# Opening of a two-layer encoder trunk: identity made first, x rows turned on landing, first two weight pieces split by quarters

## The edit

- POOL: ident's memset and the two memsets of eps come first, then the select of ident after a wait on a counter of its own, `ident_set`; the others follow. Waits on `const_pool` are renumbered (10 and 18; ScalarE's first waits for the two eps alone).
- TensorE: waits for ident only; six plain matmuls of the identity stand ahead of the first x rows in place of eight turns, none ahead of the second. The last group of four turns of x moves into the first product, behind k 0 and 1.
- Gate 0 and up 0 are both split in quarters of two k each, on ScalarE and VectorE, in an order written out by hand together with the four groups of x; TensorE waits for each quarter.
- The first product runs tokens 0 for k 0 to 3, tokens 1 for k 0 to 3, both for k 4 and 5, both for k 6 and 7.

```diff
 @block.gpsimd
-            pool.memset(ident[:, :], 0.0).then_inc(const_pool, 1)
+            pool.memset(ident[:, :], 0.0).then_inc(ident_set, 1)
+            pool.memset(eps[:, 0:1], LN_EPS).then_inc(const_pool, 1)
+            pool.memset(eps[:, 1:2], RMS_EPS).then_inc(const_pool, 1)
+            pool.wait_ge(ident_set, 1)
+            pool.affine_select(out=ident[:, :], in_=ident[:, :], compare_op=ALU.not_equal, fill=1.0, base=0,
+                               pattern=[[-1, P]], channel_multiplier=1).then_inc(ident_set, 1)
             pool.memset(mask[:, :], 0.0).then_inc(const_pool, 1)
...
-            pool.wait_ge(const_pool, 11)
-            pool.affine_select(out=ident[:, :], in_=ident[:, :], compare_op=ALU.not_equal, fill=1.0, base=0,
-                               pattern=[[-1, P]], channel_multiplier=1).then_inc(const_pool, 1)
+            pool.wait_ge(const_pool, 10)
 @block.scalar
-            act.wait_ge(const_pool, 11)
+            act.wait_ge(const_pool, 2)
...
+            def quarter_in(n, k):
+                A.activation(whi[quarter(n, k)], raw[quarter(n, k)], ACT.Copy)\
+                    .then_inc(hi_done if k == 3 else quarter_hi, 1)
+            x_hi(0)
+            act.wait_ge(half_loaded, 16)
+            quarter_in(0, 0)
+            quarter_in(0, 1)
+            x_hi(1)
+            x_hi(2)
             act.wait_ge(raw_loaded[0], 16)
-            A.activation(whi[:, 0, 4 * PC:], raw[:, 0, 4 * PC:], ACT.Copy).then_inc(hi_done, 1)
+            quarter_in(0, 2)
+            x_hi(3)
+            quarter_in(0, 3)
+            act.wait_ge(raw_loaded[1], 16)
+            for k in range(4):
+                quarter_in(1, k)
...
-                if L == 0:
-                    split_hi(1)
 @block.vector
+            x_lo(0)
+            quarter_rest(0, 0)
+            quarter_rest(0, 1)
+            x_lo(1)
+            x_lo(2)
+            quarter_rest(0, 2)
+            x_lo(3)
+            quarter_rest(0, 3)
+            for k in range(4):
+                quarter_rest(1, k)
...
-                if L == 0:
-                    split_lo(1)
 @block.tensor
-            pe.wait_ge(const_pool, 14)
-            for t in range(TT):
-                for _ in range(8):
-                    turn(bank[2][:, 0:P], ident[:, :])
-                pe.wait_ge(x_loaded[t], 16)
...
+            pe.wait_ge(ident_set, 2)
+            for _ in range(6):
+                T.matmul(bank[2][:, 0:P], ident[:, :], ident[:, :], start=True, stop=True)
+            pe.wait_ge(x_loaded[0], 16)
+            turn_x(0, 0)
+            turn_x(0, 1)
+            pe.wait_ge(x_loaded[1], 16)
+            turn_x(1, 0)
...
                     if L == 0 and f == 0:
-                        rows(g, 0, TOK_BANKS[0][0], range(0, 4))
-                        rows_ready(1)
+                        pe.wait_ge(x_in_lo, 1)
+                        rows(g, 0, TOK_BANKS[0][0], range(0, 2))
+                        turn_x(1, 1)
+                        rows(g, 0, TOK_BANKS[0][0], range(2, 4))
+                        pe.wait_ge(x_in_lo, 3)
                         rows(g, 1, TOK_BANKS[1][0], range(0, 4))
-                        rows(g, 0, TOK_BANKS[0][0], range(4, KD)).then_inc(ly.tok_ready, 1)
-                        rows(g, 1, TOK_BANKS[1][0], range(4, KD)).then_inc(pieces_used, 1)
+                        rows(g, 0, TOK_BANKS[0][0], range(4, 6))
+                        pe.wait_ge(x_in_lo, 4)
+                        rows(g, 1, TOK_BANKS[1][0], range(4, 6))
+                        rows(g, 0, TOK_BANKS[0][0], range(6, KD)).then_inc(ly.tok_ready, 1)
+                        rows(g, 1, TOK_BANKS[1][0], range(6, KD)).then_inc(pieces_used, 1)
                         rows(u, 0, TOK_BANKS[0][1]).then_inc(ly.tok_ready, 1)
```

More of the change, by code:

```diff
@@ L255, in trunk @@
         const_pool = sem("const_pool")
+        ident_set = sem("ident_set")
+        quarter_hi = sem("quarter_hi")
+        quarter_lo = sem("quarter_lo")
         const_vec = sem("const_vec")
@@ L369, in trunk, with quarter, x_rows @@
                       (1, 3): 10, (2, 2): 11, (2, 3): 12}
+        def quarter(n, k):
+            return (slice(None), n, slice(2 * k * PC, (2 * k + 2) * PC))
+        def x_rows(e):
+            return (slice(None), slice(4 * (e % 2), 4 * (e % 2) + 4), slice((e // 2) * P, (e // 2 + 1) * P))
         block = ctx.enter_context(nc.Block())
@@ L422, in some_params @@
                     if todo and L == 0:
-                        sp.wait_ge(const_pool, 11)
+                        sp.wait_ge(const_pool, 10)
                     for dst, src in todo[:n]:
@@ L509, in _ @@
             pool.memset(qT[:, :, :], 1.0).then_inc(const_pool, 1)
-            pool.wait_ge(const_pool, 20)
+            pool.wait_ge(const_pool, 18)
             for L in range(DEPTH):
@@ L684, in split_hi, with x_hi @@
                 A.activation(body(whi, n), body(raw, n), ACT.Copy).then_inc(hi_done, 1)
-            act.wait_ge(const_pool, 11)
+            act.wait_ge(const_pool, 2)
             A.activation(std[:, 0:1], eps[:, 0:1], ACT.Silu).then_inc(table_loaded, 1)
-            for e in range(4):
+            def x_hi(e):
                 act.wait_ge(x0_transposed, e + 1)
[L691 to L696, removed]
-            act.wait_ge(raw_loaded[0], 16)
-            A.activation(whi[:, 0, 4 * PC:], raw[:, 0, 4 * PC:], ACT.Copy).then_inc(hi_done, 1)
+                A.activation(xT_hi[x_rows(e)], bank[X_BANKS[e]][:, :].rearrange("p (a n) -> p a n", a=4), ACT.Copy)\
+                    .then_inc(x_in_hi, 1)
+            def quarter_in(n, k):
[7 more added lines that the diff above has]
+            x_hi(2)
+            act.wait_ge(raw_loaded[0], 16)
+            quarter_in(0, 2)
[4 more added lines that the diff above has]
+                quarter_in(1, k)
             for L in range(DEPTH):
@@ L1058, in _ @@
             V = nc.vector
-            vec.wait_ge(const_pool, 11)
+            vec.wait_ge(const_pool, 10)
             V.tensor_scalar(gbit[:, :], gidx[:, :], 4, 1, ALU.logical_shift_right, ALU.bitwise_and).then_inc(const_vec, 1)
@@ L1064, in _, with x_lo, quarter_rest @@
             V.tensor_scalar(oddg[:, 0:1], oddg[:, 1:2], -1.0, 1.0, ALU.mult, ALU.add).then_inc(const_vec, 1)
-            for e in range(4):
+            def x_lo(e):
                 vec.wait_ge(x_in_hi, e + 1)
[L1067 to L1077, removed]
+                V.tensor_tensor(xT_lo[x_rows(e)], bank[X_BANKS[e]][:, :].rearrange("p (a n) -> p a n", a=4),
+                                xT_hi[x_rows(e)].bitcast(F32), ALU.subtract).then_inc(x_in_lo, 1)
+            def quarter_rest(n, k):
+                if k == 3:
+                    vec.wait_ge(hi_done, n + 1)
+                else:
+                    vec.wait_ge(quarter_hi, 3 * n + k + 1)
+                V.tensor_tensor(wlo[quarter(n, k)], raw[quarter(n, k)], whi[quarter(n, k)].bitcast(F32),
+                                ALU.subtract).then_inc(lo_done if k == 3 else quarter_lo, 1)
+            x_lo(0)
[8 more added lines that the diff above has]
+                quarter_rest(1, k)
             def split_lo(n):
@@ L1630, in turn, with turn_x @@
                 return T.transpose(dst, src, ident[:, :])
-            pe.wait_ge(const_pool, 14)
-            for t in range(TT):
-                for _ in range(8):
-                    turn(bank[2][:, 0:P], ident[:, :])
-                pe.wait_ge(x_loaded[t], 16)
[L1638 to L1641, removed]
+            def turn_x(t, b):
+                for k in range(4):
+                    ins = turn(bank[X_BANKS[2 * t + b]][:, k * P:(k + 1) * P], xtok[:, t, (4 * b + k) * P:(4 * b + k + 1) * P])
+                ins.then_inc(x0_transposed, 1)
+            pe.wait_ge(ident_set, 2)
[6 more added lines that the diff above has]
+            turn_x(1, 0)
             for L in range(DEPTH):
@@ L1663, in rows @@
                 def rows(n, t, bnk, part=range(KD)):
-                    if n:
+                    if n > 1:
                         pe.wait_ge(lo_done, n + 1)
@@ L1669, in rows @@
                     for k in part:
[L1670 to L1673, removed]
+                        if n < 2 and k in (0, 2, 4):
+                            pe.wait_ge(quarter_lo, 3 * n + k // 2 + 1)
+                        elif n < 2 and k == 6:
+                            pe.wait_ge(lo_done, n + 1)
                         ins = mm3(bank[bnk][:, 0:PC], xT_hi[:, k, tok], xT_lo[:, k, tok], hi[:, k, :], lo[:, k, :],
```

7 lines of the change are left out of this document (2 added, 5 removed).

## The program it belongs to

```
x = LN(alpha*x + 0.5 * (silu(x @ w_gate) * (x @ w_up)) @ w_down)      # FFN 1, width 2816
x = LN(alpha*x + concat(RMS(RG-LRU), RMS(attention), RMS(S5+GLU)) @ w_out)
x = LN(alpha*x + 0.5 * (silu(x @ w_gate) * (x @ w_up)) @ w_down)      # FFN 2
```

## The kernel as it stood

| | |
|---|---|
| median of 3 runs | 981.78 us (980.98 to 982.47) |
| the profiled execution: first to last instruction | 979.9 us |
| TensorE matmuls | 961.2 us busy, 98% of the span |
| TensorE weight loads | 844.4 us, 86% |
| VectorE / ScalarE / GpSimd | 69% / 54% / 26% |
| DMA | 175.47 MB, mean 179 GB/s |

### One profiled run, no edit

How to read it: one execution, slowest core, us unless ns; L and a number is a source line. 1 busy time by engine, 2 the same in 40 slices (tenths; PEclk the granted TensorE clock), 3 DMA queues, 4 the chain that set the end, 5 groups by cost and what they waited for, 6 DMA issues and landing times.

```text
span 979.9 us, 13867 instructions
## 1 busy us (share of the span) xinstructions
PE 961.2 (98%) x5622; PEld 844.4 (86%) x5622; DVE 672.0 (69%) x809; ACT 528.3 (54%) x653; POOL 254.3 (26%) x370
## 2 busy tenths in 40 slices
PE   8999999999999999999999999999999999999997
PEld 7888888899988888888888888888999798888885
DVE  5587656777888665656777776668598876565656
ACT  4464545548973454545446454563789445454551
POOL 3019997010331000000030599910012310000000
PEclk9999999999999999999999999999999999999999
DMA  9756555374245665565496555554722576565541
GB/s 327 219 190 196 179 195 185 111 222 158 75 148 177 209 195 192 182 204 175 159 270 200 174 194 193 174 181 152 204 87 87 164 233 199 178 197 189 184 160 43
DMA packets 140143, 175.47 MB, mean 179 GB/s; under 512 B 11216, under 2 KB 124464, under 8 KB 140080
## 3 DMA queue, kind: packets, MB, share of 16 engines
q1 hardware_dynamic: 138352, 168.30, 54.0%
q0 software_dynamic: 1728, 6.29, 1.9%
HBM read 173.51 MB, written 1.05 MB: 178 GB/s over the span
## 4 chain that ended last, share of the span: by engine, by line
PE 81%; DVE 8%; ACT 6%; issue 2%; SPq 1%; DMA 1%; POOL 0%; DVEq 0%; POOLq 0%
PE bank L1656 29%; PE bank L1659 15%; PE bank L1625 11%; PE bank L1626 11%; PE bank L1627 10%; PE bank L1630 2%; SPq L426 1%; ACT whi L684 1%; DVE wlo L1081 1%; DVE xtok L1301 1%; ACT u L883 1%; DVE xn L1329 1%; DVE xn L1335 1%; DVE bn L1320 1%; PE bank L1909 1%
## 5 line engine op out<-in xcount | busy, mean ns | idle before, releaser
L1081 DVE TENSOR_TENSOR wlo<-raw,whi 128x2048 fp32r<-128x2048 f32 (+1 forms) x157 | 363.7, 2324 | 112.5 <-ACT whi L684 111.8
L1656 PE MATMUL bank<-xT,whi 128*128 128x512 f32 x1280 | 320.1, 392 | 1.8 <-DVE par L1222 1.7
L684 ACT ACTIVATE whi<-raw 128x2048 fp32r<-128x2048 f32 (+1 forms) x157 | 297.2, 1896 | 12.5 <-DMA raw<-in_ffn_w_up 7.1
L1656 PEld LDWEIGHTS bank<-xT,whi 128*128 128x128 f32 x1280 | 232.1, 189 | 45.0 <-DVE par L1222 1.9
L1659 PEld LDWEIGHTS bank<-xT,wlo 128*128 128x128 f32 x1280 | 174.6, 190 | 12.5
L1659 PE MATMUL bank<-xT,wlo 128*128 128x256 f32 x1280 | 178.5, 282 | 0.0
L1625 PE MATMUL bank<-whi,act_hi 128*128 128x512 f32 x376 | 148.6, 395 | 0.0
L1626 PE MATMUL bank<-wlo,act_hi 128*128 128x512 f32 x376 | 146.8, 390 | 0.0
L1627 PE MATMUL bank<-whi,act_lo 128*128 128x512 f32 x376 | 146.6, 390 | 0.0
L733 ACT ACTIVATE gs<-bank 128x512 f32<-128x512 f32 x40 | 23.9, 596 | 155.0 <-PE bank L1659 154.9
L528 POOL TENSOR_SCALAR xtok<-xn 128x1024 f32<-128x1024 f32 x10 | 15.2, 1522 | 301.7 <-DVE xn L1335 301.7
(11 more groups left out here) (314 smaller groups left out, 1228.0 us busy)
## 6 DMA issues: line engine op xcount, KB each, us to landing
raw<-in_ffn_w_up SPq DMA_DIRECT2D x44, 1024.0 KB, 5.3
raw<-in_ffn_w_down SPq DMA_DIRECT2D x44, 1024.0 KB, 5.0
raw<-in_ffn_w_gate SPq DMA_DIRECT2D x43, 1024.0 KB, 5.3
raw<-in_w_in SPq DMA_DIRECT2D x8, 1024.0 KB, 5.4
raw<-in_w_out SPq DMA_DIRECT2D x8, 1024.0 KB, 5.1
raw<-in_w_in SPq DMA_DIRECT2D x12, 512.0 KB, 5.5
raw<-in_w_in SPq DMA_DIRECT2D x4, 780.0 KB, 4.4
lngb<-in_ln_g POOLq DMA_DIRECT2D x6, 512.0 KB, 4.1
```

The source lines that it names most:

```text
L684: A.activation(body(whi, n), body(raw, n), ACT.Copy).then_inc(hi_done, 1)
L1081: V.tensor_tensor(body(wlo, n), body(raw, n), body(whi, n).bitcast(F32), ALU.subtract).then_inc(lo_done, 1)
L1656: T.matmul(bank[bnk + ft][:, :], hi[:, k, c], xT[:, k, :, :].rearrange("p a n -> p (a n)"), start=k == 0, stop=False)
```

## A guess before measuring

TensorE, busy 98% of the span, was taken as the bound, with waits at its start and on par (line 1656). The 2.4 us gained in the opening is given back at par: no change, 981.8 us, range 979.8 to 983.5.

## Timing with the edit

Run time stayed within half a per cent, up by 0.19%.

| | executions | median us | lowest to highest | mean granted clock 0.996 or less |
|---|---|---|---|---|
| before, runs of this comparison | 20 | 980.65 | 979.67 to 982.93 | not listed |
| after | 20 | 982.40 | 980.98 to 984.75 | 15 of 20 |
| before, runs beside the first four experiments | 35 | 980.72 | 979.47 to 983.58 | 8 of 35 |

The ratio of after to before is 1.0019, with a 95% interval of 1.0013 to 1.0025: slower by 1.8 us, just inside the 0.2% that the prediction called no change, and inside its range. The 981.78 us that stood ahead of the prediction was the median of three; with twenty it is 980.65. Every execution whose span is listed took 1.7 to 1.8 us more than its span; by that the profiled execution of before, with its 979.9, took about 981.6 and was one of the slower ones.

What follows compares the result with a forecast made beforehand.

Steps and rivals of the forecast that it cites:

- no change: Whole run: gain 2.4 us, given back 2.4, 981.8 us, with or without part of (d); chance 0.60.
- The opening: Start to line 1656: TensorE gets there 2.4 us earlier, 2.0 from the start and 0.4 from stops.
- the six fillers: Plain identity matmuls ahead of the first x rows: 1.3 us, or twice that, costing nothing.
- (d): Opening: fast pace later than 9.8 us, first piece up to 3.2 us later, 983.3 at worst; worst-case chance 0.02.
- Absorption: Stop at line 1656: par still copied at 44.5, TensorE resumes at 44.80, stop grows from 1.7 to 4.1 us.
- the DMA share of 1.09: From 4 to 20 us: DMA engines always busy at 370 GB/s, so an earlier gate piece 2 gains 0.
- the second layer's 0.61 us: SP's queue: the same small load took 0.61 us there, so 3.8 of its 4.44 us is waiting for draining.
- (a): SP's queue: all issues come 1.2 us earlier, TensorE resumes at 43.6, 980.6 us; chance 0.20.
- (b): Up piece 2: lands 2 us or more earlier, the full 2.4 us stays, 979.4 us; chance 0.09.
- the old pace behind 44.80: After the stop at line 1656: TensorE works on from 44.80 us at its previous pace, with no further loss.
- (c): Line 1656: a stop over about 3 us drops the clock, costing 1.5 to 3 us, 983.3 to 984.8; chance 0.09.
- one row of the tail: Kernel's end: the granted clock falls from 1.00 to 0.50, 3.1 us after TensorE's last work.

Runs made afterwards that it cites:

- first four experiments: The runs e1 to e4, all made on the kernel after the change; the kernel before, run beside them, took 980.72 us.
- e3: Kernel after, POOL's two layer norm loads held until the first block of gate 0 is done; 983.06 us, ratio to before 1.0018.
- e5: Kernel after, three filler matmuls added ahead of the stop on par; 980.50 us, ratio to before 1.0002.
- e11: Kernel after, up 2 issued ahead of the ten small loads and first-layer layer norm loads moved out of the opening; 977.72 us, ratio to before 0.9967.
- e2: Kernel after, SP's issue of gate 2 held back to its old time, about 17.1 us; 982.34 us, ratio to before 1.0017.
- e1: Kernel after, seven filler matmuls of zeros added ahead of the stop on par; 980.12 us, ratio to before 0.9994.
- e6: Kernel before, seven filler matmuls added ahead of its stop on par; 981.07 us, ratio to before 1.0002.
- e9: Kernel before, stop lengthened by a VectorE memset of unused scratch ahead of the copy of par; 984.01 us, ratio to before 1.0028.
- e4: Kernel after, up 2 issued ahead of the ten small loads of the first layer; 978.07 us, ratio to before 0.9972.
- e8: Kernel before, unchanged, profiled a second time; no median listed, par copied 0.8 us earlier than in the first profile.
- e10: Kernel after, first-layer layer norm loads moved out of the opening, behind POOL's first four table products; 979.17 us, ratio to before 0.9981.
- e12: Kernel before, up 2 issued ahead of the ten small loads and first-layer layer norm loads moved out of the opening; 979.40 us, ratio to before 0.9988.

## Afterwards

### Why the prediction was right or wrong, point by point

**The opening (right in the profiled pair, too high as a rule).** Forecast: TensorE comes to line 1656 2.4 us earlier. In the two profiles it is 2.6 (40.45 against 43.06); against the second profile of before (42.31) it is 1.9, and in e3 TensorE came at 41.7. The first product was forecast at 8.2 and came at 7.65; in the eight profiles of the new opening it lies between 7.65 and 8.83. Two small terms were off: the six fillers took 2.93 us and not at most 2.6, which hid behind the x rows but for 0.1, and the layer norm loads went out 1.1 us earlier (11.80 against 12.88), not 0.5. The rival (d), a late fast pace, did not happen in after's profile, where the four turns at 7.2 us ran fast. It did in three of the eight: in e3, e5 and e11 the same four turns took 1.12 us instead of 0.66, and the matmuls stood 0.21 us apart until 10.7, 14.1 and 10.8. In none of the six profiles of the old opening is the first product slow. In e3 and e5 the stop hid it, as (d) said; e11 has no stop. The granted clock reads 1.00 through all of this, so the slow pace of the start is seen in the spacing only. With the chance of 0.02 (d) meant its worst case; the milder one was put in with "no change", and there it belongs.

**Absorption (right).** That the end of the stop does not follow the opening was argued from the DMA share of 1.09 and from the second layer's 0.61 us, against the chain of waits, which leads back to gate 2. The first profile of after seemed to say otherwise (up 2 at 30.8 instead of the forecast 32.2); the second profile of before, e2 and above all e5 say it was right: in e5 TensorE came 3 us later than in after's profile, and `par` was copied at 43.34 against 43.36. The stop was forecast at 4.1 us and is 3.2 in after's profile, 4.0 in e2's. What the forecast lacked was the spread: in nine profiles, of the two kernels (before twice) and of the six experiments that leave the order and the bytes of SP's loads (e1, e2, e3, e5, e6, e9), up 2 was issued anywhere from 30.8 to 32.2 us. One profile is no place for an absolute time to 1 us. Rivals (a) and (b) needed that shift and fall with it.

**The clock (the step that failed).** The sum took "the old pace behind 44.80", that is, the stop of 1.7 + 2.4 us as free. The rival (c) had the mechanism, its place, its point of decision and its price, from one row of the tail, and a chance of 0.09. It was the case that came: the fall at 2.9 us in after's profile, and 15 of 20 executions low. The forecast stop of 4.1 was already past the tail's 3.1 by 1 us, so by its own figures the chance was far too small. The argument against ("it need not fall every time") was right in itself, and one row could not price it: in the 14 profiles the tail's fall came 2.4 us (e4) to 5.3 us (e8) after the last matmul, in eight of them within 4.1. The price of 1.5 to 3 us was right, though it was taken from the slow pace of the opening, which the granted clock does not show: 1.5 in after's profile, 1.6 in e9's, 2.8 in e2's. The 2.3 between the medians of the changed kernel and e1 hold 0.5 of the wait on `kpad` as well, if the profiles stand for the rest. The tail of e4, whose last matmul ends at 970.06:

```profile
970.00:974.00 4.00, 0.06 (x1) 0.00 (x0) 3.69 (x7) 0.29 (x1) 0.00 (x0) 0.81 0.00 0
```

The Trainium skill's advice in "TensorE: Matmul & The Clock Gate", Why this matters for your kernels, against idle gaps above some 3 us, was the better forecast. The traces agree with it at the stop: the falls came 2.9, 3.3 and 3.7 us after the last work in after's, e2's and e9's profiles, and none with stops of 1.1 to 1.7. Before the change eight of 35 were low although the stop is 1.7 us in both its profiles; its stop may now and then be longer, but no low execution of before was profiled, so that stays open.

**The time.** 981.8 was forecast and 982.40 measured. That it came so near is luck, two errors that met: the base was 1.1 us too high (a median of three), and the change cost 1.8 us instead of nothing. By the profiles the clock is the larger part of the 1.8; the longer `kpad` wait, 0.5 there, stood in no term of the sum, and its cause is open. "Same" by the bound of 0.2%, at its edge; the interval of the ratio leaves out 1.

### What to carry to other kernels

A stop of the tensor engine is not a neutral place to lose a gain. When work ahead of a fixed event is made faster, add what it gains to the wait at that event; if that comes near the idle time after which the granted clock fell anywhere in the traces (the tail of a kernel shows one, and it moved between 2.4 and 5.3 us from one profile to the next, so take several), the change can cost more than it brought, and a few idle matmuls, or the move that removes the wait, must come first. List the mean granted clock of each execution beside its time: here it split one kernel's runs into two groups that a median hides. And take the gain of an opening from several profiles: here the spread between executions was as large as the gain.

### What was not expected of the hardware

- The idle time after which the clock fell differs between executions: 2.4 to 5.3 us in the tails, 2.9, 3.3 and 3.7 at the stop. In e9 it fell 0.6 us after work had resumed. A stop of about 2.5 us may be enough in some (e5, 3 of 11 low), but that length is an estimate (3.2 us less three fillers, of which seven took 1.6 off in e1), and no low execution of e5 was profiled. The clock returned 3.1 us after work resumed in after's profile, 4.0 in e9's and 6.1 in e2's (44.69 to 50.8).
- The landing of one 1 MB piece (up 1, issued at 5.1 us in all of these) moved between 12.8, 15.4 and 17.6 us after its issue in before, after and e4; with the layer norm loads out of the way ScalarE began on it at 17.6 to 17.8 in each of e10, e11 and e12.
- An issue on SP's queue blocked for 2.9 us in before and 4.7 us after the change for the same small load, because it was issued earlier and stood until nearly the same moment (20.4 and 20.9 us).
